# Mixture-of-experts rounds and table loads of a two-block model: a fold one unit later, another layout of the activations, another table set

## The diff under test

Three things are changed. The table of ScalarE ahead of a reciprocal root is loaded by naming a set that holds both Ln and Exp, where an Ln of one column, behind a wait for ScalarE's last instruction, had made the compiler load one. In every round from expert 1 on, TensorE folds the gate's low rows after unit 3 where it was after unit 2. And VectorE writes the activations `eact` contiguous, where it wrote them with columns of equal remainder by 4 put together; the transposes on TensorE now pick every fourth column.

```diff
--- before.py
+++ after.py
@@ -783,8 +783,7 @@
 
             def ln_table():
 
-                V.settle()
-                V.send(A(spare_a[:, :], epsc[:, :], ACT.Ln))
+                act.preload_act_table_set("natural_log_exp_and_others")
 
             def rsqrt(out_, in_, scale, sem):
 
@@ -1529,11 +1528,9 @@
                    xgT[:, b, :, 0:BK].bitcast(F32), ALU.subtract).then_inc(s("e_xlo"), 1)
 
             def expert_act(e, b):
-                by_k = lambda a: a.rearrange("q (p k) -> q p k", k=4)
                 dve.wait_ge(s("e_folded"), 2 * e + 2)
                 dve.wait_ge(s("e_sg"), e + 1)
-                TN(eact[:, b, :].rearrange("q (k p) -> q p k", k=4), by_k(esg[:, b, :]), by_k(M[0:BK, 3, :]),
-                   ALU.mult).then_inc(s("e_act"), 1)
+                TN(eact[:, b, :], esg[:, b, :], M[0:BK, 3, :], ALU.mult).then_inc(s("e_act"), 1)
 
             def act_low(e, b):
                 dve.wait_ge(s("e_ahi"), e + 1)
@@ -2103,7 +2100,8 @@
             def turn_act(b):
                 carry_wait(pj[:, 0, 0:1])
                 for k in range(4):
-                    ins = turn(pj[:, 0, BK * k:BK * k + BK], eact[:, b, P * k:P * k + P], ident[0:BK, 0:BK])
+                    ins = turn(pj[:, 0, BK * k:BK * k + BK], eact[:, b, :].rearrange("q (p k) -> q p k", k=4)[:, :, k],
+                               ident[0:BK, 0:BK])
                 ins.then_inc(s("e_aturned"), 1)
 
             def pe_round(e, par, gathers):
@@ -2126,7 +2124,7 @@
                         if not isinstance(e, int) or e >= 2:
                             pe.wait_ge(s("e_ytok"), e - 1)
                     unit(unit_no(e, v), split_slot(par, v), v, par if v < 4 else 1 - par)
-                    if v == 2:
+                    if v == 3:
                         fold_low_rows(e, 0)
                     elif v == 4:
                         fold_low_rows(e, 1)
```

## The program it belongs to

```python
def rms_normalize(x):
    xf = x.astype(jnp.float32)
    xf = xf * lax.rsqrt(jnp.mean(xf * xf, axis=-1, keepdims=True) + EPS)
    return xf.astype(x.dtype)
...
def hier_moe(h, w_grp, w_exp, w1, w3, w2):
    ...   # top-1 of 4 groups, then top-2 of its 8 experts; 32 experts, D = 1024, D_EXPERT = 512
    def expert_block(args):
        xb, e = args
        return (jax.nn.silu(xb @ w1[e]) * (xb @ w3[e])) @ w2[e]
```

## Baseline

| what | us |
|---|---|
| time, median of 3 (2716.0 to 2718.95) | 2717.46 |
| profiled execution, own time | 2719.03 |
| its span | 2717.3 |
| PE busy in the span | 2443.7 (90%) |
| DVE busy | 1611.6 (59%) |
| ACT busy | 1251.3 (46%) |
| ACT `ew_hi` x198, busy | 375.0 |
| DVE `ew_lo` x198, busy | 447.5 |

### Profiler output for the unedited kernel

The page is one execution under the profiler, slowest core; times in us unless marked ns, Lnnn a source line. Parts: engine busy times, 40 slices in busy tenths (PEclk is TensorE's granted clock), DMA queues, the critical chain, the costliest instruction groups (busy, mean ns, idle before and its releaser), DMA issues.

```text
span 2717.3 us, 29109 instructions
## 1 busy us (share of the span) xinstructions
PE 2443.7 (90%) x11256; PEld 1912.7 (70%) x11256; DVE 1611.6 (59%) x1875; ACT 1251.3 (46%) x1346; POOL 186.9 (7%) x182
## 2 busy tenths in 40 slices
PE   3998999998999999689999989989969988888857
PEld 2787788886777787458888868768746666666645
DVE  6777765543667736553323345443268888888843
ACT  1322322223456545442222344443248888888732
POOL 1001000001000000010000100000002222222010
PEclk7999999999999999889999989989979999999969
DMA  7554455532222131013332322123349999999731
GB/s 264 186 186 155 133 184 169 173 124 85 62 74 66 62 93 63 31 55 101 100 101 82 105 82 88 38 69 104 123 169 386 394 400 399 396 401 398 313 120 55
DMA packets 256245, 447.68 MB, mean 165 GB/s; under 512 B 13936, under 2 KB 222732, under 8 KB 230796
## 3 DMA queue, kind: packets, MB, share of 16 engines
q1 hardware_dynamic: 247052, 416.84, 43.0%
q0 software_dynamic: 5344, 18.09, 2.0%
q10 hardware_dynamic: 3744, 11.27, 1.1%
HBM read 429.40 MB, written 16.78 MB: 164 GB/s over the span
## 4 chain that ended last, share of the span: by engine, by line
PE 80%; DVE 7%; ACT 5%; issue 4%; DMA 3%; POOL 0%; SPq 0%; ACTq 0%; POOLq 0%; DVEq 0%
PE pj L1886 19%; PE pj L1888 19%; PE pj L1887 19%; PE M L2085 3%; PE M L2086 3%; PE M L1876 2%; PE pj L2092 2%; PE pj L2093 2%; PE pj L2094 2%; DMA eraw<-in_w_dram 2%; ACT ew_hi L919 1%; PE M L1985 1%; DVE ew_lo L1523 1%; DVE acc L1223 1%; DMA raw<-in_ada_w_dram 1%
## 5 line engine op out<-in xcount | busy, mean ns | idle before, releaser
L1886 PE MATMUL pj<-h_hi,w_hi 128*128 128x512 f32 x1600 | 645.2, 403 | 34.5 <-DVE h_lo L1274 15.1
L1231 DVE TENSOR_TENSOR w_lo<-raw,w_hi 128x1024 fp32r<-128x1024 f32 (+1 forms) x300 | 358.2, 1227 | 504.2 <-ACT w_hi L782 503.5
L1887 PE MATMUL pj<-h_lo,w_hi 128*128 128x512 f32 x1600 | 628.7, 393 | 0.0
L1888 PE MATMUL pj<-h_hi,w_lo 128*128 128x512 f32 x1600 | 628.5, 393 | 0.0
L1523 DVE TENSOR_TENSOR ew_lo<-eraw,ew_hi 128x2048 fp32r<-128x2048 f32 x198 | 447.5, 2286 | 66.8 <-ACT ew_hi L919 66.7
L919 ACT ACTIVATE ew_hi<-eraw 128x2048 fp32r<-128x2048 f32 x198 | 375.0, 1911 | 72.5 <-PE pj L2094 43.3
L782 ACT ACTIVATE w_hi<-raw 128x1024 fp32r<-128x1024 f32 (+1 forms) x300 | 298.2, 1036 | 201.2 <-PE pj L1888 142.2
L1886 PEld LDWEIGHTS pj<-h_hi,w_hi 128*128 128x128 f32 x1600 | 304.4, 190 | 108.3 <-issue 45.8
L1888 PEld LDWEIGHTS pj<-h_hi,w_lo 128*128 128x128 f32 x1600 | 303.7, 190 | 65.8
L1887 PEld LDWEIGHTS pj<-h_lo,w_hi 128*128 128x128 f32 x1600 | 304.2, 190 | 63.3 <-issue 2.2
L2085 PE MATMUL M<-ew_hi,xgT 128*128 128x512 f32 x528 | 214.1, 406 | 1.9 <-DVE xgT L1528 1.9
(11 more groups left out here) (434 smaller groups left out, 3025.8 us busy)
## 6 DMA issues: line engine op xcount, KB each, us to landing
eraw<-in_w_dram SPq DMA_DIRECT2D x198, 1024.0 KB, 8.8
raw<-in_ada_w_dram SPq DMA_DIRECT2D x48, 1024.0 KB, 5.0
raw<-in_f_w_in_dram SPq DMA_DIRECT2D x44, 1024.0 KB, 5.0
raw<-in_w_in_dram SPq DMA_DIRECT2D x20, 1024.0 KB, 5.0
raw<-in_f_w_out_dram SPq DMA_DIRECT2D x16, 1024.0 KB, 4.8
raw<-in_m_w_in_dram SPq DMA_DIRECT2D x16, 1024.0 KB, 5.2
raw<-in_a_w_in_dram SPq DMA_DIRECT2D x12, 1024.0 KB, 5.1
y_rows<-ytok ACTq DMA_DIRECT2D x33, 256.0 KB, 6.8
```

What stands on the lines that cost most here:

```text
L1231: V.send(TN(w_lo[:, q % 4, 0:z - b, :], raw[:, n % 3, b - s0:z - s0, :], w_hi[:, q % 4, 0:z - b, :].bitcast(F32), ALU.subtract), s("lo_rea ...
L1886: mm(o, wh, hi[:, k, :], start=k == 0, stop=False)
L1887: mm(o, wh, lo[:, k, :], start=False, stop=False)
L1888: ins = mm(o, wl, hi[:, k, :], start=False, stop=k == G["nk"] - 1)
```

## Timing with the edit

The kernel needs nearly the same time, 0.46% less.

| | us |
|---|---|
| before, median of 6 (2716.0 to 2718.95) | 2717.44 |
| with the change, median of 6 (2702.64 to 2707.8) | 2705.7 |
| ratio | 0.9954, 95% interval 0.9944 to 0.9965 |
| span of the profiled execution | 2704.1 (before 2717.3) |

The kernel became 11.7 us faster. The interval leaves no doubt that it is faster, but the gain is smaller than was forecast, and the time lies outside the forecast's range.

The account below looks back on a forecast made before the run. The prediction took TensorE to bound the kernel outside the experts and a ring of engines of about 16.9 us to bound an expert round. It summed 2717.5 - 15.4 (table loads) - 16 (fold) = 2686 us, range 2671 to 2703.

Parts of the forecast that it names:

- The twelve roots of the steps: Steps outside the experts: the table load between Ln and Exp goes, 1.28 us each, 15.4 us, all on the path.
- The eight roots of the state-space mixer: State-space mixer: each root loses a table load, but TensorE has other products beside them; counted as nothing.
- The fold one unit later: Expert rounds: the gate's fold behind unit 3 fills TensorE's wait; about 0.5 us a round, 31 to 33 rounds, about 16 us.
- The chain: Expert round: the engines form a ring of about 16.9 us; TensorE idles 1.85 us ahead of the gate's fold.
- The DMA as the limit of the rounds: Expert rounds: the DMA moves some 400 GB/s and would have to move about 3% more, or the fold's gain is lost.
- The contiguous product: VectorE's product in the expert rounds: saves time where VectorE then waits for ScalarE anyway; counted as nothing.
- The case that gave the fold nothing: Expert rounds: if the DMA can't move about 3% more, the fold's half of the gain, about 16 us, is lost.

Follow-up runs that it names:

- the early turns: The full change with the turns of the next tokens moved from ahead of unit 4 to ahead of unit 3: 2702.27 us against 2718.55, ratio 0.9944.

## Looking back

### Why the prediction was right in one half and wrong in the other

The main cause of the measured gain is the table load that went from between the Ln and the Exp of the twelve reciprocal roots of the steps. With the table set alone changed the kernel took 2703.9 us against 2718.6, 14.6 us less, and with the fold alone moved it took 2719.0 us, no gain. The full change took 2705.7 us. The fold was to bring 16 us more and brought none: in about every third round TensorE's clock fell to half and gave back what the other rounds had won, and the DMA would have held the rounds at about 17 us had the clock stayed whole.

- **The twelve roots of the steps, 12 x 1.28 = 15.4 us.** Right in kind and nearly in size: 14.6 us, with an interval of the ratio of 0.9932 to 0.9965, or 9.5 to 18.5 us. The exponential starts right behind the logarithm (1180.47 + 0.69, then 1181.19). In the traces of the kernel before and of the full change the lead at the second to the fifth of these roots and behind them is 2.39, 3.67, 4.96, 6.24 and 7.63 us, so 1.3 to 1.4 us for each; the sixth and seventh gave 0.9 and 0.5 us. The Trainium skill, "ScalarE: Activation LUTs", section "Table sets: the hidden batching unit", says that a logarithm and then an exponential need one load in the set used here. The trace agrees where that set is named; the four roots of HGRN2, where it is not, still take two loads. The same section puts a load at about 2.7 us; here the one between the Ln's end and the Exp's start cost 1.3 us (before, 1189.28 to 1190.58), and the measurement decides.
- **The eight roots of the state-space mixer, counted as nothing.** Right. The lead over the kernel before stood at 7.63 us at the first of them and at 7.64 us at the sixth and the seventh (starts of the Ln: 782.37 against 774.74, and 1059.30 against 1051.66 at the sixth). At the next step's root it was 8.11 us, so the eight together gave 0.5 us at most.
- **The fold one unit later, 0.5 us in each of 31 to 33 rounds, together 16 us.** This is the step that failed. The chain was read rightly: where nothing else interferes a round takes 16.5 us, 0.45 us less than before. But the step took TensorE's matmuls to keep their speed, and it counted the gain in full though the loads were already near the DMA's rate. The wait moved from ahead of the fold of the gate's low rows to behind the turns (small transposes) of the next tokens, and there it made one stretch of 2.2 us with nothing but these turns in it. In 11 of 30 rounds the granted clock then fell to the 1.2 GHz level for some 3.4 us, and such a round took 18.1 us: against rounds of 17.0 us, 19 x 0.45 = 8.6 us were won and 11 x 1.1 = 12.1 us lost. Before, two of the 30 rounds had been of 18.5 us, which are no longer there; so the 30 rounds took 512.2 us where they had taken 511.8. The two intervals behind them lost 3.1 us more to the clock (25.9 us for 22.7). With the fold alone moved, 12 of 30 rounds had the low clock. The cause was tried by two other kernels: with four matmuls whose result is not used put into the wait the clock was whole in all 30 rounds, and with the turns put one weight unit earlier, ahead of unit 3, in all but one. The first of them kept TensorE busier (96% against 92%), so that it isn't the load on TensorE that lowers the clock.
- **The two levels of the clock.** The granted clock was at 0.50 or 1.00 wherever a window lay wholly on one side of a change. It fell behind a wait of 1.3 us with the turns beside it, and came back some 3.4 us later, with TensorE multiplying all the while. The Trainium skill, "TensorE: Matmul & The Clock Gate", section "Part 1: The HAM clock gate (the "warmup" mystery)", says that a monitor of TensorE's activity holds the array at half its clock until it has been busy for a while. The trace agrees.
- **The DMA as the limit of the rounds.** The prediction named it as a risk: it would have to move 3% more. It held up nothing in the full change, where no wait in the rounds ended with it, and where half of one weight unit left out of the loads changed nothing (2705.8 us). It is the next ceiling, and it is close: with the turns ahead of unit 3 the clock held, and ScalarE then waited 20 times for weights between 2260 and 2460 us, a load took 12.1 us from issue to landing against 8.3, and the kernel took 2702.3 us, only 1.6 us less than with the table set alone, which is within the spread of the two. So the risk was real: without the dips too the fold would have given little. With the same half unit left out as well it took 2690.1 us, and 30 rounds took 494.9 us, 16.9 us less than before. So the 16 us are there, behind the clock and the DMA together.
- **The contiguous product, counted as nothing.** Right as far as it was tried: the product took 0.67 us for 1.07, and the time went into a wait for ScalarE. VectorE's waits for `ew_hi` between 2150 and 2530 us were 39.8 us before, 39.1 us with the fold alone moved, and 46.7 us in the full change. The dips of the clock come without it. It was not run alone, so an effect of a few us isn't excluded.
- **The range, 2671 to 2703 us, missed 2705.7.** The case that gave the fold nothing is 2717.5 - 15.4 = 2702 us, and it stood at the very edge of the range. It had two ways to come about, the clock and the DMA, and only the second was seen; the range should have reached well beyond it, as a gain of 16 us that meets either of them is nearly all lost.

What stays open: why the dip comes in one round of two to three and not in all, why the kernel before has two such rounds and the early turns have one, and whether an idle wait of 2.2 us in one piece would do the same as turns and wait together.

### What to carry to other kernels

When a wait of TensorE moves, look at what it comes to stand beside. Here it came to stand beside small transposes, and the two together cost the clock in 11 of 30 rounds; with the transposes put between two full units it fell in one. Where a loop moves its bytes at the DMA's full rate, every engine's gain in it has that as its ceiling; compare the bytes of one round over the rate with the round itself before the rest is summed. A load of a function table between two dependent activations lies on the path where the next engine waits for their result (twelve roots here, about 1.3 us each), and not where TensorE has other products meanwhile (the eight roots of the state-space mixer). A set that holds both functions takes it away, while a load ahead of the first can hide behind the engine that it waits for.

### What the runs showed of the hardware that was not expected

- A stretch of 2.2 us with nothing but small transposes and a wait, in rounds where TensorE is otherwise busy, went ahead of half the clock for some 3.4 us in 11 of 30 rounds and cost 1.6 us each. The kernel before, with a wait of 1.85 us apart from the transposes, had two such rounds in 30.
- The rounds with the full bytes never held 16.5 us for long: with a whole clock the DMA moved 397 to 399 GB/s, and the time from issue to landing of 1 MB was 12.1 us, against 8.3 us in the full change and 9.3 us before. The Trainium skill, "DMA: Bandwidth & Descriptors", section "Measured (HBM→SBUF, 128 partitions, SWDGE, issued from GpSimd)", has 425 GB/s for 16 MB on one core; these rounds, with gathers and stores beside the loads, stayed at 400.
- The DMA's limit showed only after a while: with the turns one unit earlier the first seven intervals between rounds took 16.3 to 16.5 us, and only the later ones about 17. A load landed after 9.3 us at the median between 2040 and 2140 us, and after 12.0 us in the 100 us behind. That fits weight buffers whose slack is used up first, which was not tried.
